# Moving the output matrix's staging rows out of the x buffers of a hybrid mixer kernel

### What does this kernel compute?

```python
def mixer_layer(x, c, S0, ...):
    mod = jax.nn.silu(c) @ w_ada + b_ada
    shift, scale, gate = jnp.split(mod, 3, axis=-1)          # one row each per sequence
    h = rmsnorm(x, norm_g) * (1.0 + scale[:, None]) + shift[:, None]
    z = h @ w_in                                             # u | v | ga | q | f | i | gb
    a_out = u * (W_sp . layernorm(v) + b_sp) * silu(ga)      # group A
    o, S_fin = hgrn2_chunkwise(silu(q), k(f), i, log_f, S0)  # group B, carried state
    b_out = rmsnorm(o) * silu(gb)
    out = concat(a_out, b_out) @ w_out
    x = x + gate[:, None] * out                              # gate: one row per sequence
    return x, S_fin, v
# then: rmsnorm(x) * (1 + scale_f) + shift_f
```

### What was edited?

The row blocks go through SG (two slots), EI and E as a ring of four, and the gate row through MIXB, read as F32. All iterations then have the same order for the x loads and the norm passes of the next group, and the eight products are spread over the iteration: 0 before the fourth `dve_bn`, 1 behind it, 2 and 3 among the first four state updates (`dve_st`), 4 and 5 among the last four, 6 and 7 among the attention masks (`dve_att`). The first two block loads and the gate load are issued at the end of the iteration before. The writers of SG, EI and E wait for the products that read them.

```diff
     def wout_slot(sq, k):
-        return X[:, k % 4, :] if sq == 0 else flat(XU[:, 2 * (k % 3):2 * (k % 3) + 2, :]) if sq < NSEQ else WOSF[k % 6]
+        return X[:, k % 4, :] if sq == 0 else flat((SG[:, 0:2, :], SG[:, 2:4, :], EI[:], E[:])[k % 4]) if sq < NSEQ else WOSF[k % 6]
     def wout_ring(sq):
-        return 4 if sq == 0 else 3 if sq < NSEQ else 6
+        return 4 if sq < NSEQ else 6
     def gate_of(sq):
-        return SHF[:] if sq == 0 else flat(E[:])
+        return SHF[:] if sq == 0 else flat(MIXB[:]).bitcast(F32)
...
# act_ga
+        if g > 1 and g % 4 == 1 and cg % 2 == 0:
+            act.wait_ge(s_wog.sem, 8 * (g // 4) + 5 + cg // 2)
# act_ln
+        if g > 1 and g % 4 == 1 and h == 0:
+            act.wait_ge(s_wog.sem, 8 * (g // 4) + 7)
# dve_scan
+        if g > 1 and g % 4 == 1 and h == 0:
+            dve.wait_ge(s_wog.sem, 8 * (g // 4) + 8)
...
# dve_iter; sq is the sequence in iterations 5, 9 and 13, else -1
         for t in range(4):
             if t == 3:
                 dve_fin(dve, q, 0)
+                dve_wout(dve, sq, 0)
             dve_bn(dve, g, t)
+        dve_wout(dve, sq, 1)
         dve_nb(dve, g)
-        late = sq >= 0
-        if late:
-            dve_wout(dve, sq, 0)
-            dve_wout(dve, sq, 1)
         for n in range(4):
             dve_st(dve, p, n)
             if n == 1:
                 dve_fin(dve, q, 1)
+                dve_wout(dve, sq, 2)
             if n == 3:
+                dve_wout(dve, sq, 3)
                 dve_fin(dve, q, 2)
-            if late:
-                dve_wout(dve, sq, 2 + n)
...
-        if late:
-            dve_st(dve, p, 4)
-            dve_wout(dve, sq, 6)
-            dve_st(dve, p, 5)
-            dve_wout(dve, sq, 7)
-            dve_st(dve, p, 6)
-            dve_st(dve, p, 7)
-        else:
-            ...
+        dve_xm(dve, g + 1, 0)
+        dve_st(dve, p, 4)
+        dve_wout(dve, sq, 4)
+        dve_h(dve, g + 1, 0)
+        dve_st(dve, p, 5)
+        dve_xm(dve, g + 1, 1)
+        dve_st(dve, p, 6)
+        dve_wout(dve, sq, 5)
+        dve_h(dve, g + 1, 1)
+        dve_st(dve, p, 7)
         dve_att(dve, p, 0)
+        dve_xm(dve, g + 1, 2)
         dve_att(dve, p, 1)
+        dve_h(dve, g + 1, 2)
+        dve_wout(dve, sq, 6)
         dve_att(dve, p, 2)
         dve_fin(dve, q, 3)
         dve_att(dve, p, 3)
+        dve_wout(dve, sq, 7)
...
-        if late:
-            for t in (0, 1):
-                dve_xm(dve, g + 1, t)
-                dve_h(dve, g + 1, t)
         dve_rn(dve, p, 2)
         dve_rn(dve, p, 3)
-        dve_xm(dve, g + 1, 2 if late else 3)
-        dve_h(dve, g + 1, 2 if late else 3)
+        dve_xm(dve, g + 1, 3)
+        dve_h(dve, g + 1, 3)
         dve_scan(dve, g, 2)
         for i in range(4):
             dve_xr(dve, p, i)
-        if late:
-            dve_xm(dve, g + 1, 3)
-            dve_h(dve, g + 1, 3)
...
# sp_gate, sq > 0
-            sp.wait_ge(s_qd.sem, s_qd.done(4 * sq))
-            sp.wait_ge(s_dec.sem, s_dec.done(4 * sq))
+            sp.wait_ge(s_out.sem, s_out.done(4 * sq - 1))
# sp_wout, first use of a slot, 0 < sq < NSEQ
-            sp.wait_ge(d_ht[k].sem, d_ht[k].done(4 * sq + 1))
             if k == 0:
-                sp.wait_ge(d_ht[3].sem, d_ht[3].done(4 * sq + 1))
+                sp.wait_ge(s_mixa.sem, s_mixa.done(4 * sq))
+            if k == 2:
+                sp.wait_ge(s_ki.sem, s_ki.done(4 * sq))
+            if k == 3:
+                sp.wait_ge(s_qd.sem, s_qd.done(4 * sq))
+                sp.wait_ge(s_dec.sem, s_dec.done(4 * sq))
# sp_program, iteration it, behind sp_kt and sp_gb
-            if late:
-                for k in range(3):
-                    sp_wout(sp, g // 4, k)
-                sp_gate(sp, g // 4)
-                for k in range(3, 8):
-                    sp_wout(sp, g // 4, k)
-                for t in (2, 0, 1):
-                    sp.wait_ge(s_wog.sem, 8 * (g // 4) + (7, 8, 6)[t])
-                    sp_xn(sp, g + 1, t)
-            else:
-                for t in range(4):
-                    sp_xn(sp, g + 1, t)
+            if sq:
+                sp_wout(sp, sq, 2)
+            for t in range(3):
+                sp_xn(sp, g + 1, t)
+                if sq and t < 2:
+                    sp_wout(sp, sq, 3 + t)
+            if sq:
+                for k in range(5, 8):
+                    sp_wout(sp, sq, k)
+            sp_xn(sp, g + 1, 3)
             for t in range(4):
                 sp_y(sp, q, t)
             sp_x(sp, p)
-            if late:
-                sp_xn(sp, g + 1, 3)
...
+            if it % 4 == 0:
+                sp_wout(sp, it // 4, 0)
+                sp_wout(sp, it // 4, 1)
             sp_ht(sp, g + 1)
+            if it % 4 == 0:
+                sp_gate(sp, it // 4)
```

More of the change, by code:

```diff
@@ L747, in act_iter @@
             act_sq2(act, q, t)
-        late = it % 4 == 1 and it > 1
         act_f(act, g, 0)
@@ L751, in act_iter @@
         for h in (1, 2, 3):
-            if not late:
-                act_sq(act, g + 1, h - 1)
+            act_sq(act, g + 1, h - 1)
             act_f(act, g, h)
@@ L766, in act_iter @@
         act_ga(act, g, 0)
-        if not late:
-            act_sq(act, g + 1, 3)
+        act_sq(act, g + 1, 3)
         act_ga(act, g, 1)
         act_cast_f(act, it, 11)
-        if late:
-            act_sq(act, g + 1, 0)
-            act_sq(act, g + 1, 1)
         act_ga(act, g, 2)
         act_ga(act, g, 3)
-        if late:
-            act_sq(act, g + 1, 2)
         act_ln(act, g, 0)
@@ L1153, in dve_iter @@
                 dve_fin(dve, q, 1)
+                dve_wout(dve, sq, 2)
             if n == 3:
+                dve_wout(dve, sq, 3)
                 dve_fin(dve, q, 2)
-            if late:
-                dve_wout(dve, sq, 2 + n)
         dve_cast_f(dve, it, 0)
-        if late:
-            dve_st(dve, p, 4)
-            dve_wout(dve, sq, 6)
-            dve_st(dve, p, 5)
-            dve_wout(dve, sq, 7)
-            dve_st(dve, p, 6)
-            dve_st(dve, p, 7)
-        else:
[L1167 to L1178, removed]
+        dve_xm(dve, g + 1, 0)
+        dve_st(dve, p, 4)
+        dve_wout(dve, sq, 4)
+        dve_h(dve, g + 1, 0)
+        dve_cast_f(dve, it, 2)
+        dve_st(dve, p, 5)
+        dve_xm(dve, g + 1, 1)
+        dve_cast_w(dve, it, 3)
+        dve_st(dve, p, 6)
+        dve_wout(dve, sq, 5)
+        dve_h(dve, g + 1, 1)
+        dve_cast_f(dve, it, 4)
+        dve_modr(dve, it, 0)
+        dve_st(dve, p, 7)
         dve_att(dve, p, 0)
-        if not late:
-            dve_xm(dve, g + 1, 2)
+        dve_xm(dve, g + 1, 2)
         dve_cast_f(dve, it, 6)
         dve_att(dve, p, 1)
-        if not late:
-            dve_h(dve, g + 1, 2)
+        dve_h(dve, g + 1, 2)
+        dve_wout(dve, sq, 6)
         dve_att(dve, p, 2)
@@ L1398, in pool_iter @@
         pool_y(pool, q, 0)
-        if not late:
-            pool_rstd(pool, g + 1, 0)
+        pool_rstd(pool, g + 1, 0)
         pool_cast_w(pool, it, 3)
@@ L1407, in pool_iter @@
         pool_y(pool, q, 2)
-        if not late:
-            pool_rstd(pool, g + 1, 1)
+        pool_rstd(pool, g + 1, 1)
         pool_y(pool, q, 3)
         pool_cast_w(pool, it, 5)
-        if late:
-            pool_rstd(pool, g + 1, 0)
         pool_mixa(pool, g, 0)
@@ L1657, in sp_program @@
             g, p, q = it, it - 1, it - 2
-            late = it % 4 == 1
+            sq = it // 4 if it % 4 == 1 else 0
             sp_kt(sp, p)
```

### What does the profiler show before the change?

The page is one execution under the profiler, slowest core; times in us unless marked ns, Lnnn a source line. Parts: engine busy times, 40 slices in busy tenths (PEclk is TensorE's granted clock), DMA queues, the critical chain, the costliest instruction groups (busy, mean ns, idle before and its releaser), DMA issues.

```text
span 1398.8 us, 21478 instructions; the slowest of 8 cores (1378.2 to 1398.8 us)
## 1 busy us (share of the span) xinstructions
PE 1206.2 (86%) x6786; PEld 559.1 (40%) x6786; DVE 995.5 (71%) x1459; ACT 736.8 (53%) x1261; POOL 765.5 (55%) x565
## 2 busy tenths in 40 slices
PE   2488976999999988999999989999999899997631
PEld 0133323354545443444444444444444435454310
DVE  1554536697979679878787887878788779776624
ACT  3035435456565645474747365656564655654521
POOL 0126403375757475757575756666676756555623
PEclk9587777899999999999999999999999999999766
DMA  9785474645434563344426652435256453231362
GB/s 290 233 279 153 144 233 139 178 135 122 136 91 143 127 221 90 107 117 140 122 90 146 212 155 68 158 98 157 71 168 173 151 135 136 65 121 31 119 170 82
DMA packets 157730, 199.64 MB, mean 143 GB/s; under 512 B 107306, under 2 KB 111402, under 8 KB 156596
## 3 DMA queue, kind: packets, MB, share of 16 engines
q1 hardware_dynamic: 157308, 197.16, 47.5%
q10 hardware_dynamic: 312, 1.10, 0.3%
HBM read 137.35 MB, written 35.45 MB: 124 GB/s over the span
## 4 chain that ended last, share of the span: by engine, by line
PE 37%; issue 20%; DVE 16%; POOL 13%; DMA 9%; ACT 3%; SPq 1%; DVEq 0%; POOLq 0%; ACTq 0%
PE bank L271 37%; POOL QD L1375 5%; POOL KI L1373 3%; DMA WOG<-w_ada 2%; DVE MIXB L1106 2%; DVE ST L1062 2%; DVE KT L1105 2%; DMA X<-w_adaf 2%; DMA E<-modscr 2%; DVE XU L976 2%; DVE E L1096 1%; DVE XU L968 1%; DVE WOG L1010 1%; POOL MIXA L1362 1%; DVE KI L1082 1%
## 5 line engine op out<-in xcount | busy, mean ns | idle before, releaser
L271 PE MATMUL bank<-HT,Win 128*128 128x512 bf16 (+1 forms) x2720 | 615.8, 380 | 38.3 <-ACT VH L669 15.1
L271 PEld LDWEIGHTS bank<-HT,Win 128*128 128x128 bf16 x2720 | 253.2, 101 | 333.5 <-issue 93.9
L271 PE MATMUL bank<-Win,HT 128*128 128x512 bf16 (+1 forms) x1040 | 244.6, 390 | 19.4 <-DMA HT<-XU 17.6
L1341 POOL TENSOR_TENSOR SBF<-ST,DEC 128x512 bf16<-128x512 f32 x124 | 198.6, 1605 | 73.4 <-DVE ST L1062 58.8
L1322 POOL TENSOR_TENSOR X<-X,SHF 128x1024 f32<-128x1024 f32 x64 | 172.3, 2706 | 7.8 <-DVE X L1020 7.8
L1062 DVE SCALAR_TENSOR_TENSOR ST<-ST,DEC,bank 128x128 f32<-128x128 f32 x496 | 138.4, 338 | 39.9 <-PE bank L271 30.8
L1362 POOL TENSOR_TENSOR MIXA<-SG,KI 128x512 bf16<-128x512 f32 (+1 forms) x68 | 98.8, 1455 | 120.2 <-DVE KI L1082 120.2
L271 PE MATMUL bank<-WOG,MIXA 128*128 128x512 bf16 x512 | 133.9, 401 | 29.2 <-DVE WOG L1010 12.9
L271 PEld LDWEIGHTS bank<-Win,HT 128*128 128x128 bf16 (+1 forms) x1040 | 102.2, 100 | 139.5 <-issue 40.1
L1373 POOL TENSOR_TENSOR KI<-TH,EI 128x512 bf16<-128x512 f32 (+1 forms) x68 | 94.1, 1384 | 110.3 <-ACT EI L708 106.9
L271 PE MATMUL bank<-WOG,MIXB 128*128 128x512 bf16 x512 | 127.9, 389 | 0.0
(11 more groups left out here) (142 smaller groups left out, 1509.8 us busy)
## 6 DMA issues: line engine op xcount, KB each, us to landing
X<-xp SPq DMA_DIRECT2D x64, 512.0 KB, 6.1
yp<-X SPq DMA_DIRECT2D x64, 512.0 KB, 3.8
XU<-xp SPq DMA_DIRECT2D x63, 512.0 KB, 5.1
XU<-w_out SPq DMA_DIRECT2D x24, 512.0 KB, 4.5
X<-w_ada SPq DMA_DIRECT2D x8, 1024.0 KB, 8.9
X<-w_adaf SPq DMA_DIRECT2D x8, 1024.0 KB, 7.4
X<-w_in SPq DMA_DIRECT2D x6, 1024.0 KB, 15.0
WOG<-w_in SPq DMA_DIRECT2D x5, 1024.0 KB, 14.5
```

The source lines that it names most:

```text
L271: return nc.tensor.matmul(out, lhsT, rhs, start=start, stop=True, skip_group_check=True)
L1341: nc.gpsimd.tensor_tensor(SBF[:, n, :, :], S[:], dec.unsqueeze(2).broadcast_to([128, 4, 128]), ALU.mult).then_inc(s_sbf.sem, 1)
```

### How fast was the old version?

| | before |
|---|---|
| median of 3 runs (lowest to highest) | 1399.34 us (1399.01 to 1403.22) |
| the profiled execution: its time, span of its slowest core | 1400.38 us, 1398.8 us |
| spans of the eight cores | 1378.2 to 1398.8 us |
| PE busy | 1206.2 us (86%) |
| DVE busy | 995.5 us (71%) |
| POOL busy | 765.5 us (55%) |
| ACT busy | 736.8 us (53%) |
| DMA, mean share of 16 engines' time | 47.5% in the one data queue |
| chain that ended last | PE 37%, issue 20%, DVE 16%, POOL 13%, DMA 9%, ACT 3% |

### What was expected?

PE was taken to bound the kernel, with 68.6 us of work in an ordinary iteration of 69.5 us. Rebuild cost 39.2 us less 17.4 us that stays gave a gain of 22 us: 1377 us, 1366 to 1389 us 8 times in 10.

### Faster or slower?

The kernel now needs 1.1% less time.

The changed kernel takes 0.9891 of the time of the kernel before (95% interval 0.9845 to 0.9938), which is about 15 us less (9 to 22 us by the interval), or 1384 us; the forecast was 1377 us, within 1366 to 1389 us. In some executions of either kernel the cores of one die ran at a lower granted clock, and the ratio is formed without them.

What follows compares the result with a forecast made beforehand.

Steps and rivals of the forecast that it cites:

- the rebuild costs 39.2 us: Iterations 5, 6 and 9 to 14: rebuilding the output matrix takes 39.2 us above ordinary iterations, the most the change can return.
- the iterations behind the rebuild: Iterations 6, 10, 14: removing late norm passes ends PE's 2.70 us idle and slow group; 0.5 us stays in each.
- Product 0 ahead of the fourth statistics pass: Rebuild iterations: standing before that pass, it delays the bias, and with it PE, by 1.2 us.
- Product 1: Rebuild iterations: it fits into the 1.41 us that DVE waits for POOL.
- the gate's landing: Rebuild iterations: the gate lands about when product 0 wants it; 0.7 us added.
- The slow matmuls behind the longer wait: Rebuild iterations: PE's idle time nears 2.70 us, so 0.8 us, half of the slow group's 1.5 us.
- The step that failed: Rebuild iterations, after product 1: 1.8 us for late state updates and 0.8 us for DVE and POOL contention.
- The state updates: Rebuild iterations: products 2 to 5 make the last state updates late, taken as 1.8 us.
- 0.8 us for contention with GpSimd: Rebuild iterations: an allowance of 0.8 us for contention between DVE and POOL.
- 5.3: The cost in us expected to stay in each of the three rebuild iterations.
- 17.4: The total cost in us expected to stay: 5.3 in each rebuild iteration and 0.5 in each following one.
- 13.1 us free: DVE's free time in an ordinary iteration, set against eight products of 1.2 us, 9.6 us together.

### Why the prediction had the right direction and range, but too large a gain

The main cause of the outcome: staging elsewhere lets the norm passes of the next rows return to their ordinary places, and most of the 15 us come from that. With everything else as changed and only those passes (with the fourth x load and its statistics) late again, the kernel took 0.9971 of the old kernel's time instead of 0.9891, so about 11 of the 15 us went away. On the mean of the eight cores the cost of the three rebuilds was 38.5 us in the old kernel, 24.4 us in the changed one and 36.0 us in this one, so 11.6 of 14.1 us. A smaller part comes from spreading the products: with the norm passes in their ordinary places and the products in the old order (two behind the bias, then one behind each of the first six state updates) the cost was 27.7 us, 3.3 us more. What remains is VectorE's time in the eight products: done on 128 of 1024 columns, they let the kernel run in 1354 us and made the rebuild iterations 70.6, 70.0 and 69.3 us long, where 69.5 us is ordinary. Bringing an eighth of the loads with the products whole changed nothing there.

- That TensorE bounds this part and that the rebuild costs 39.2 us, the ceiling of any gain, was right: ordinary iterations stayed at 69.5 us, and with narrow products nearly all of it went away.
- That the iterations behind the rebuild would come back to about 70 us was right: they fell from 72.9, 73.0 and 72.8 to 69.9, 69.5 and 69.5 us. The wait for the bias was 2.70 us there and had come from norm passes that delayed the last VectorE work of the iteration before; it fell to 1.18 us, where 0.81 us is ordinary. For what stays in these iterations 0.5 us each was set, and 0.4, 0 and 0 us were measured.
- Product 0 ahead of the fourth statistics pass was to delay TensorE by 1.2 us. The wait for the bias was 2.00 us instead of 0.81 us, which is that 1.2 us, but in part by luck. Product 1 was to fit into VectorE's wait for GpSimd at no cost. It did not: while it ran, GpSimd's variance step took 1.08 us instead of 0.19 us, and the bias step began 2.0 us late. What made up for it is that the bias step itself took 0.16 us here and 0.99 us in ordinary iterations, where it runs beside a GpSimd multiplication and not beside a memset. With narrow products the variance step took 0.20 us and TensorE waited 0.18 us, so the two products cost 1.8 us at this place.
- For the gate's landing 0.7 us was set, and nothing was lost: issued at 465.21 us, it landed 5.8 us later, 1.4 us before product 0 began (iteration 5). Cutting the loads of the gate and the row blocks to an eighth changed no rebuild iteration of the slowest core by more than 0.3 us.
- The slow matmuls behind the longer wait were set at 0.8 us in each iteration; there were none in two and 1.7 us in the third, 0.6 us on the mean.
- The step that failed is the size of what stays behind product 1. The state updates were given 1.8 us per rebuild; TensorE waited 3.1, 3.4 and 1.9 us for them. And products 6 and 7 were left out: only 0.8 us for contention with GpSimd stood there, but TensorE waited 2.4 us in each rebuild for the group A product behind product 7 and the step that follows it. With products 6 and 7 alone made narrow, the three iterations fell from 77.3, 77.5 and 77.8 to 74.6, 74.5 and 73.7 us (1.7 us of the last fall are slow matmuls that stayed away), and 9.0 us went on the mean of the cores, 3.0 us in each. The waits measured, 1.2 us at the bias, 2.8 us at the state updates and 2.4 us at the group A product, and 0.6 us of slow matmuls make 7.0 us per rebuild. TensorE was also busy for 1.0 us longer in each, which no run takes apart. That is 8.0 us on the mean, not 5.3, and the cost left was 24.4 us, not 17.4.

The reason behind the failed step is in the free time that was set against the products. VectorE had 13.1 us free in an ordinary iteration and the products were counted with 9.6 us. But the eight products took 12.3, 11.5 and 12.0 us in the three rebuilds, since the last took 3.00 us each time and another one 2.06 or 1.74 us in two of them. The 0.8 us for contention was thus 1.9 to 2.7 us on VectorE in the products alone. In iteration 5 VectorE was busy for 68.9 us, 12.5 us more than ordinarily, and that fills an ordinary iteration of 69.5 us, with its waits for TensorE not yet counted. Measured against an ordinary iteration, TensorE slipped by 1.2 us at the bias, 3.0 and 4.7 us at the two waits for state updates, 6.2 us at the first wait for a group A product and 7.8 us behind the last one: once VectorE was late it caught up nowhere before the output product.

Where the products stand matters less than the norm passes. Back in the old order, but with the norm passes in their ordinary places, the three rebuild iterations took 234.9 us on the slowest core, against 232.6 us spread out, and 3.3 us more on the mean of the eight cores: the waits moved from the bias and the last group A products to the state updates.

### What carries over to other kernels?

When a block of side work is to be spread over an engine's gaps, add up the engine's busy time in the iteration that gets it, with each piece at the duration it has beside its neighbours' traffic and not at its shortest; when that sum comes near the iteration's length, the engine in front waits for it wherever the pieces are put (of 27.7 us a better spread took away 3.3 us here). Look also at the step of the other engine that the gap waits for: a piece in the gap can make that step longer, as product 1 did with GpSimd's variance. What gave time here was something else: freeing the buffers in which the next iteration's early work lives, so that this work need not stand in front of the last results. A test that makes the side work narrow and keeps its loads, and its mirror that makes the loads narrow and keeps the work, tells the two costs apart in two runs. And where every core runs the same program, compare a stretch over all cores and not only on the slowest: here the cores of the changed kernel agreed to 0.6 us on it, while the time of the whole kernel moved by 4 us.

### What did the runs show of the hardware?

Of the 24 products of 128x1024 from two SBUF operands on the slowest core of the changed kernel, 19 took 1.2 us, two took 1.74 and 2.06 us, and the last one of each rebuild took 3.00 us. In iteration 5 this one began at 510.28 us, beside a GpSimd addition of SBUF operands that ran from 509.84 to 512.20 us. The product ended 1.1 us after that addition, about as if it had only begun then. In the other direction GpSimd's variance step took 1.08 instead of 0.19 us where it began 0.17 us behind a product of 1.20 us. The addition:

```profile
509.84 2.36 POOL L1303 TENSOR_TENSOR X<-X,SHF 128x1024 f32<-128x1024 f32 x1 [0.79 <-DVE X L1014]
```

The Trainium skill's page "SBUF — State Buffer", section "SBUF: two separate sides", says that a VectorE instruction with two SBUF inputs and a GpSimd instruction that reads SBUF take one shared pair of ports in turn, each for its whole length. By that rule, the trace agrees: 3.00 us is the rest of the addition (1.92 us) and the product's own time of about 1.1 us.

The clock did not answer a wait of one length in one way. After a wait of 2.00 us, 16 matmuls took 3.61 us at a granted clock of 1.00 (2.4 GHz) in iteration 9 and 5.30 us at 0.68, partly at 1.2 GHz, in iteration 13 of the changed kernel. With products 6 and 7 narrow, waits of 2.01 us in all three rebuilds were followed by 3.61 us at 1.00. No run here shows what decides it. The two windows:

```profile
764.00:767.60 3.60, 3.57 (x18) 1.52 (x20) 3.38 (x6) 3.42 (x6) 3.28 (x2) 1.00 1.02 419
1050.10:1055.40 5.30, 5.30 (x19) 1.96 (x20) 3.34 (x6) 4.91 (x9) 4.98 (x3) 0.68 1.01 404
```
